# One transformer-like block on eight cores: a reordered start, first round, last round and final store

## What was changed

The w_in weights of the GLU are laid out and loaded in four pieces, one for each chunk, and the u weights are issued last. In the fill, products of the identity with itself, whose result is not used (`keep_warm`), are put between the first transposes, and the row for the gating bias is multiplied after the first transposes. In round 0 the first GLU chunk, the convolution weights `cw`, the halo products and the scaling of the next group's tiles stand in another order. In the last round FFN tiles 1 and 2 are scaled and transposed one GLU chunk later. The last tile's normalisation uses a square root on ScalarE and a reciprocal on VectorE in place of GpSimd's power, and VectorE scales both halves. The hunks left out declare semaphores, two statistics columns and the new weight views.

```diff
...
@@ -269,7 +273,7 @@
                         sp.wait_ge(s["p_sp"], 16)
                 sp.dma_start_transpose(out=out[:, :, 128 * j:128 * j + 128], in_=xs[n % 2]).then_inc(s[f"d_T{n % 2}"], 16)
-            sp.wait_ge(s["d_wb0"], 16)
+            sp.wait_ge(s["d_wb1"], 16)
             sp.wait_ge(s["a_sq1"], 4)
             for k in range(4):
                 load_x(4 + k)
@@ -293,17 +297,18 @@
                 store_h(g, 0)
                 if g == NG - 1:
                     transpose_tile(1 + NT)
-                    transpose_tile(1 + NT + 1)
                 store_h(g, 1)
                 if g < NG - 1:
                     for k in range(4):
                         sp.wait_ge(s["a_sq1"], tile_of(4 * g + k) + 1)
                         load_x(4 * g + 4 + k)
                 load_hs(g, 0)
+                store_h(g, 2)
+                if g == NG - 1:
+                    transpose_tile(1 + NT + 1)
+                store_h(g, 3)
                 if g == NG - 1:
                     transpose_tile(1 + NT + 2)
-                store_h(g, 2)
-                store_h(g, 3)
                 transpose_tile(1 + NT + 3 if g == NG - 1 else tile_of(4 * g + 4))
                 load_hs(g, 1)
                 if g < NG - 1:
@@ -359,16 +364,6 @@
                 gp.wait_ge(s["a_sq3"], t + 1)
                 rsqrt(r3[:, t:t + 1], ss3[:, t:t + 1], RMS_EPS, "g_r3")
-            def y_rsqrt_last():
-
-                gp.wait_ge(s["a_sq3"], NT)
-                gp.wait_ge(s["a_lh"], 1)
-                i = n_eps[0] % 2
-                gp.tensor_scalar(out=eps[i], in0=ss3[:, NT - 1:NT], scalar1=ss3h, scalar2=RMS_EPS, op0=ALU.add,
-                                 op1=ALU.add).then_inc(s["g_eps"], 1)
-                n_eps[0] += 1
-                gp.wait_ge(s["g_eps"], n_eps[0])
-                gp.tensor_tensor(out=r3[:, NT - 1:NT], in0=eps[i], in1=half, op=ALU.pow).then_inc(s["g_r3"], 1)
             def load_gate_up(p):
                 b, n, f0 = p % 2, PORTIONS[p], OFFS[p] * 1024
@@ -390,23 +385,24 @@
                     gp.wait_ge(s["p_dn"], 4 * NG * (p - 1))
                 gp.dma_start(out=wdb[b][:, 0:1024 * n], in_=wd_d[:, f0:f0 + 1024 * n]).then_inc(s[f"d_wd_{b}"], 16)
-            def load_win(q, lo, hi, done):
-                lo, hi = 4096 * q + lo, 4096 * q + hi
+            def load_win(lo, hi, done):
                 gp.dma_start(out=win_f[:, lo:hi], in_=win_d[:, lo:hi]).then_inc(s[done], 16)
             gp.memset(half, -0.5).then_inc(s["g_half"], 1)
             gp.wait_ge(s["g_half"], 1)
             gp.wait_ge(s["d_x0"], 16)
-            load_win(0, 0, 2048, "d_wv0")
+            load_win(8192, 10240, "d_wv0")
             x_rsqrt(0)
-            load_win(0, 2048, 4096, "d_wv1")
+            load_win(10240, 12288, "d_wv1")
             x_rsqrt(1)
-            load_win(1, 0, 4096, "d_wb0")
+            load_win(0, 2048, "d_wb0")
             x_rsqrt(2)
-            load_win(2, 0, 4096, "d_wb1")
+            load_win(2048, 4096, "d_wb1")
             x_rsqrt(3)
-            load_win(3, 0, 4096, "d_wu")
             x_rsqrt(4)
+            load_win(4096, 6144, "d_wb2")
+            load_win(6144, 8192, "d_wb3")
+            load_win(12288, 16384, "d_wu")
             for i in range(NG):
                 for j in range(4):
                     v_rsqrt(4 * i + j)
...
@@ -631,10 +625,11 @@
                 ins = pe.matmul(bank(4 + hf), lhsT=ones[0:1, :], rhs=g1row[0:1, 512 * hf:512 * hf + 512], start=True, stop=True)
             ins.then_inc(s["p_g"], 1)
             held[4] = held[5] = (s["v_grow"], 1)
-
-            pe.wait_ge(s["d_bs"], 16)
-            pe.matmul(bank(6), lhsT=ones[0:1, :], rhs=bsrow[0:1, :], start=True, stop=True).then_inc(s["p_bs"], 1)
-            held[6] = (s["a_bs"], 1)
+            def keep_warm(n):
+
+                for _ in range(n):
+                    pe.matmul(bank(7), lhsT=identb, rhs=identb.unsqueeze(1).broadcast_to([128, 4, 128]), start=True, stop=True)
+
             pe.wait_ge(s["v_small"], 1)
             def z_v_half(j, hf):
@@ -644,16 +639,24 @@
                     wait_bank(b)
                     pe.wait_ge(s["a_T"], j + 1)
                 for dc in range(4 * hf, 4 * hf + 4):
-                    ins = pe.matmul(bank(b), lhsT=xsT[0][:, dc, 128 * j:128 * j + 128], rhs=win[:, 0, dc, :],
+                    ins = pe.matmul(bank(b), lhsT=xsT[0][:, dc, 128 * j:128 * j + 128], rhs=win_v[:, dc, :],
                                     start=(dc == 0), stop=(dc == 7))
                 if hf == 1:
                     ins.then_inc(s["p_zv"], 1)
                     held[b] = (s["a_gv"], j + 1)
+            keep_warm(5)
             transposes(0, 0)
+
+            pe.wait_ge(s["d_bs"], 16)
+            pe.matmul(bank(6), lhsT=ones[0:1, :], rhs=bsrow[0:1, :], start=True, stop=True).then_inc(s["p_bs"], 1)
+            held[6] = (s["a_bs"], 1)
+            keep_warm(9)
             transposes(1, 1)
+            keep_warm(8)
+            transposes(2, 0)
+            keep_warm(4)
             z_v_half(0, 0)
-            transposes(2, 0)
             z_v_half(1, 0)
             transposes(3, 1)
             z_v_half(2, 0)
@@ -667,9 +670,8 @@
                 g = i - 1
                 if i == 0:
                     for k in range(4):
-                        if k == 2:
+                        if k == 3:
                             z_halo()
-                        if k == 3:
                             pe.wait_ge(s["v_ones"], 1)
                             pe.wait_ge(s["v_wst"], 2)
@@ -815,12 +817,12 @@
             act.activation(out=junk[:, 0:128], in_=ones, func=AF.Square, scale=1.0 / 32.0).then_inc(s["a_warm"], 1)
             last_square.append((s["a_warm"], 1))
             x_square(0)
-            act.wait_ge(s["p_bs"], 1)
-            act.copy(out=bsb, in_=bank(6).rearrange("p (h i) -> p h i", h=4)).then_inc(s["a_bs"], 1)
             x_square(1)
             evacuate(0, 0)
             x_square(2)
             evacuate(1, 1)
+            act.wait_ge(s["p_bs"], 1)
+            act.copy(out=bsb, in_=bank(6).rearrange("p (h i) -> p h i", h=4)).then_inc(s["a_bs"], 1)
             x_square(3)
             evacuate(2, 0)
             act.wait_ge(s["d_xh"], 16)
@@ -834,13 +836,12 @@
                     gelu_v(4 * i + j)
                 if i == 0:
                     for k in range(4):
-                        if k == 2:
+                        if k == 3:
                             act.wait_ge(s["p_zh"], 1)
                             act.activation(out=sigh, in_=bank(6, 128), func=AF.Tanh, scale=0.5).then_inc(s["a_thh"], 1)
                         tanh(glu_of(0, k), ZB_BANKS[k][0])
-                        if k >= 2:
-                            x_square(2 * k)
-                            x_square(2 * k + 1)
+                    x_square(4)
+                    x_square(5)
                 else:
                     tanh(glu_of(i, 0), ZB_BANKS[0][0])
                     for k in range(4):
@@ -856,6 +857,9 @@
                     tanh(glu_of(i, 3), ZB_BANKS[3][0])
                 for h in range(4):
                     gelu_u(i, h)
+                    if i == 0 and h == 0:
+                        x_square(6)
+                        x_square(7)
                     if 1 <= i < NG - 1:
                         x_square(4 * (i + 1) + h)
                 if i >= 1:
@@ -884,12 +888,15 @@
                     if c < 4 and NU - 5 <= ui - 1 < NU - 2:
                         y_square(4 * (ui - 1 - NU + 5) + c)
             for j in range(4):
+                if j == 2:
+                    act.wait_ge(s["a_sq3"], 1)
+                    act.activation(out=std, in_=ss3[:, 0:1], func=AF.Sqrt, scale=1.0).then_inc(s["a_std"], 1)
                 y_square(NT - 4 + j)
-            act.wait_ge(s["v_og"], 1)
-            act.wait_ge(s["g_r3"], NT)
-            act.activation(out=ot[3][:, 512:1024], in_=ot[3][:, 512:1024], func=AF.Identity,
-                           scale=r3[:, NT - 1:NT]).then_inc(s["a_oh"], 1)
-            act.wait_ge(s["a_oh"], 1)
+            act.wait_ge(s["a_lh"], 1)
+            act.wait_ge(s["v_eps"], 1)
+            act.wait_ge(s["a_std"], 1)
+            act.activation(out=std, in_=ss3h, func=AF.Sqrt, scale=1.0, bias=ss3e).then_inc(s["a_std"], 1)
+            act.wait_ge(s["v_out"], NT + 1)
             act.dma_start(out=y_v[:, NT - 1, 512:1024], in_=ot[3][:, 512:1024]).then_inc(s["d_yh"], 16)
...
@@ -1004,19 +1011,20 @@
                         s["v_acc"], 1)
             def output_last():
-
                 t = NT - 1
-                dve.wait_ge(s["d_y3"], 16 * (t // 4))
+                dve.wait_ge(s["a_sq3"], NT)
+                dve.tensor_scalar(out=ss3e, in0=ss3[:, t:t + 1], scalar1=RMS_EPS, scalar2=1.0, op0=ALU.add,
+                                  op1=ALU.mult).then_inc(s["v_eps"], 1)
+                output(NT - 2)
+                dve.wait_ge(s["a_std"], 2)
+                dve.reciprocal(out=r3[:, t:t + 1], in_=std).then_inc(s["v_r3"], 1)
```

(93 more changed lines are left out.)

## What the kernel has to compute

```python
xn = rms_norm(h, norm1_g)
z = jnp.einsum('bsd,de->bse', xn, w_in)
y_a = gmlp_spatial_gating(z[..., :1024], ...)
y_b = conformer_conv_module(z[..., 1024:], ...)
h = h + jnp.einsum('bse,ed->bsd', jnp.concatenate([y_a, y_b], axis=-1), w_out)
h = h + swiglu(rms_norm(h, norm2_g), w_gate, w_up, w_down)
return rms_norm(h, final_norm_g)
```

## The kernel as it stood

| what | value |
|---|---|
| median of 3 runs (lowest to highest) | 710.26 us (710.01 to 713.25) |
| profiled execution, its own time | 711.45 us |
| its span on the slowest core (core 0) | 709.9 us |
| spans of the eight cores | 702.9 to 709.9 us |
| TensorE (PE) busy | 681.6 us, 96% |
| VectorE (DVE) busy | 308.5 us, 43% |
| ScalarE (ACT) busy | 183.3 us, 26% |
| GpSimd (POOL) busy | 96.2 us, 14% |
| DMA, mean over the span | 86 GB/s |

### One profiled run, no edit

The page is one execution under the profiler, slowest core; times in us unless marked ns, Lnnn a source line. Parts: engine busy times, 40 slices in busy tenths (PEclk is TensorE's granted clock), DMA queues, the critical chain, the costliest instruction groups (busy, mean ns, idle before and its releaser), DMA issues.

```text
span 709.9 us, 11019 instructions; the slowest of 8 cores (702.9 to 709.9 us)
## 1 busy us (share of the span) xinstructions
PE 681.6 (96%) x3632; PEld 317.5 (45%) x3696; DVE 308.5 (43%) x371; ACT 183.3 (26%) x301; POOL 96.2 (14%) x216
## 2 busy tenths in 40 slices
PE   4998999999999999999999999999999999999995
PEld 1543544543544544444444444444444444444442
DVE  2477266265464254523323233233333333356535
ACT  4442553553353341111111111111111111123213
POOL 2322233233202310100100000100010000011102
PEclk9999999999999999999999999999999999999998
DMA  8988994397179754391640000730016300022212
GB/s 193 180 209 148 139 230 78 81 164 120 47 126 151 102 82 84 85 160 37 92 87 0 1 1 0 119 60 1 0 18 103 60 0 1 1 90 90 118 60 118
DMA packets 52184, 61.00 MB, mean 86 GB/s; under 512 B 32002, under 2 KB 42370, under 8 KB 51108
## 3 DMA queue, kind: packets, MB, share of 16 engines
q1 hardware_dynamic: 46340, 36.45, 22.7%
q0 software_dynamic: 5648, 23.60, 21.1%
q10 hardware_dynamic: 144, 0.26, 0.1%
HBM read 66.03 MB, written 10.52 MB: 108 GB/s over the span
## 4 chain that ended last, share of the span: by engine, by line
PE 77%; DMA 14%; issue 2%; SPq 2%; DVE 2%; ACT 1%; POOL 1%; POOLq 0%; DVEq 0%; ACTq 0%
PE psall L591 43%; PE psall L604 19%; DMA h_scratch<-arena 4%; PE psall L573 4%; PE psall L529 4%; DMA arena<-arena 4%; PE psall L471 2%; PE psall L619 2%; DMA arena<-w_in 2%; DMA arena<-x 2%; DMA arena<-h_scratch 2%; SPq L253 1%; PE psall L544 1%; PE psall L516 1%; DMA arena<-bsb 1%
## 5 line engine op out<-in xcount | busy, mean ns | idle before, releaser
L591 PE MATMUL psall<-arena 128*128 128x512 bf16 x1379 | 314.3, 379 | 2.6 <-DMA arena<-w_up 0.7
L591 PEld LDWEIGHTS psall<-arena 128*128 128x128 bf16 x1408 | 137.5, 98 | 167.2 <-issue 2.0
L604 PE MATMUL psall<-arena 128*128 128x512 bf16 x627 | 148.5, 379 | 0.7
L983 DVE TENSOR_TENSOR arena<-arena,psall 128x512 bf16<-128x512 f32 x88 | 60.5, 688 | 191.5 <-PE psall L591 183.6
L812 ACT ACTIVATE arena<-psall 128x512 f32<-128x512 f32 x88 | 52.2, 595 | 315.9 <-PE psall L591 315.9
L989 DVE TENSOR_TENSOR arena<-arena,psall 128x1024 f32<-128x1024 f32 x72 | 88.0, 1222 | 84.1 <-PE psall L604 84.1
L604 PEld LDWEIGHTS psall<-arena 128*128 128x128 bf16 x640 | 62.5, 98 | 75.8 <-issue 0.5
L729 ACT ACTIVATE arena<-arena 128x1024 bf16<-128x1024 f32 (+2 forms) x50 | 52.0, 1040 | 104.1 <-DVE arena L975 43.6
L332 POOL TENSOR_SCALAR arena<-arena 128x1 f32<-128x1 f32 (+1 forms) x80 | 23.8, 298 | 274.4 <-ACT arena L729 206.5
L471 PE MATMUL psall<-arena 128*128 128x512 bf16 x248 | 56.1, 379 | 0.4
L573 PE MATMUL psall<-arena 128*128 128x512 bf16 x251 | 55.6, 379 | 0.3
(11 more groups left out here) (72 smaller groups left out, 316.5 us busy)
## 6 DMA issues: line engine op xcount, KB each, us to landing
arena<-h_scratch SPq DMA_DIRECT2D x32, 270.0 KB, 8.3
arena<-x SPq DMA_DIRECT2D x16, 512.0 KB, 10.2
y<-arena SPq DMA_DIRECT2D x15, 512.0 KB, 2.6
arena<-w_gate POOLq DMA_DIRECT2D x9, 512.0 KB, 8.5
arena<-w_up POOLq DMA_DIRECT2D x9, 512.0 KB, 12.6
arena<-w_in POOLq DMA_DIRECT2D x3, 1024.0 KB, 18.5
arena<-w_down POOLq DMA_DIRECT2D x3, 1024.0 KB, 8.8
arena<-w_down POOLq DMA_DIRECT2D x2, 1280.0 KB, 19.6
```

What stands on the lines that cost most here:

```text
L591: ins = pe.matmul(bank(bk), lhsT=wt[:, 1024 * c + 128 * dc:1024 * c + 128 * dc + 128], rhs=hnT[g][:, dc, :], start=(dc == 0), stop=(dc == 7))
L604: ins = pe.matmul(bank(bk + hf), lhsT=actT[ui % 2][:, c, 128 * j:128 * j + 128], rhs=wdb[p % 2][:, 1024 * c + 512 * hf:1024 * c + 512 * hf ...
L983: dve.tensor_tensor(out=actT[ui % 2][:, c, :], in0=sl[m % 2], in1=bank(PU_BANKS[m % 2]), op=ALU.mult).then_inc(s["v_act"], 1)
```

## Measured

The kernel needs nearly the same time, 0.36% more.

The changed kernel takes 713.19 us (median of 15 runs) against 710.26 us (15 runs). The ratio is 1.0036, with a 95% interval of 1.0027 to 1.0045: about 2.6 us slower. Two of the 15 executions of the changed kernel had one die slowed (735.1 and 755.5 us): a median here is over all executions, a ratio over the others alone. Its profiled execution took 712.99 us, with a span of 710.9 us on core 6, the slowest; the eight spans lie between 703.1 and 710.9 us.

What follows compares the result with a forecast made beforehand. TensorE was taken to bound the kernel, with only fill, waits for the first convolution and tail able to give time. +2 - 0.3 - 1 = +0.7 us, less a little, gave 710.5 us, range 707.0 to 713.5.

Steps and rivals of the forecast that it cites:

- Round 0: First round: about 2.5 us more TensorE stall; the next group's last scaling and the convolution's input load about 2 us later.
- The build of the convolution weights as the first reason of that stall: Round 0: VectorE's 4.42 us weight build, now between the first and second GLU product, named first for 2.5 us more stall.
- Fill, "ends 1 to 1.5 us earlier": Kernel start: after 26 dummy products, z_v starts later, near 18.9 us, but at full rate, and ends 1 to 1.5 us earlier.
- The strongest way to be faster: Round-0 products slip into VectorE's gaps, the fill's 1.5 us survives, the convolution loses its wait and slow clock: 706 us.
- Last round, "0.3 us at most": Last round: GLU products go ahead of two scalings, so stores leave earlier; worth 0.3 us at most.
- Tail, "1 us earlier": Kernel end: square root and reciprocal replace GpSimd's power, VectorE does both halves; last store near 705.7, 1 us earlier.
- The sum: Whole kernel: +2 - 0.3 - 1 = +0.7 us, less a little for possibly overestimated round-0 stalls, giving 710.5 us.
- the +2: Fill and round 0 together: everything from the convolution's input load on moves about 2 us later, despite the earlier start.

## Review

### Why the prediction was partly right

The prediction's range, 707.0 to 713.5 us around 710.5, holds the measured 713.19 us, but near its upper end. It put the chance of a move within 0.5% highest, and the move was 0.36%.

**Main cause.** Two parts of the change made the kernel slower: the new order of round 0, and nearly as much the dummy products of the fill, whose result is not used. Eight kernels were traced: the two compared and six in which parts of the change were undone or made alone. In the four with the new order, TensorE needed 18.6 to 20.8 us, core by core, from the first GLU product to the first u product; in the four with the old order, 16.5 to 17.3 us. Changed alone, the order took the kernel from 710.99 to 715.31 us (ratio 1.0066, from only four executions); undone alone, it brought the changed kernel from a ratio of 1.0036 to 1.0003. Without the dummy products alone the ratio was 1.0007, and with neither part 0.9974.

**Round 0.** The prediction expected 2.5 us more stall of TensorE there, and the last scaling of the next group's tiles, and the loads behind it, about 2 us later. It was right in mechanism, and right in the size of the stall: the third GLU chunk waits 0.78 us and the bias product 1.43 us on all eight cores, and the stretch from the first GLU product to the first u product grew by 2.6 us on six of them. The delay behind it was undersized. The first u product came 3.3 us later on the median core, the last scaling and the loads of the convolution's input 4.2 us, and the first convolution product 3.1 us. Two things were left out. The fill gave nothing of the earlier start that was set against the stall. And the stall itself can cost clock: on two of the eight cores TensorE's granted clock fell to 0.50 behind the 1.4 us wait, and the next GLU chunk took 4.97 and 4.83 us instead of 3.62, so that the stretch grew by 4.3 us there. The Trainium skill, "TensorE: Matmul & The Clock Gate", Part 1, says that the default state is the slow one and that activity releases it; the traces agree on the two levels.

**The build of the convolution weights as the first reason of that stall.** Mostly wrong. With this 4.42 us step of VectorE alone put back, the kernel took 712.68 us (ratio 1.0042), and the stretch to the first u product was shorter by only about 0.3 us on the median core. The wait before the bias product only went from 1.4 to 1.0 us. What is left of it stands behind the halo products, placed directly ahead of a step that needs their bank, which the prediction named second. The prediction's other statement, that taking the build from its later place frees nothing that TensorE waits for, agrees with this run.

**Fill, "ends 1 to 1.5 us earlier".** This is the step that failed. It supposed that the dummy products would be done and the fast rate reached when the first weight product could start, near 18.9 us. In the trace of the slowest core they kept 0.43 us each up to 16.6 us, so a fixed number of them took longer than the idle time that they were to fill. On the median core the first weight product started at 20.1 us instead of 17.3, and the first GLU product at 28.2 us instead of 27.9. Without the dummy products the latter started at 26.9 us. So a gain of about 1 us was there in the rest of the new fill, and the dummies took it back. They also spread the cores: 25.9 to 29.3 us with them, 26.2 to 27.3 without. In the kernel with old round 0 and dummies, one core had risen to the fast rate by 11 us, and its GLU products began at 24.9 us. The metric is the slowest core. Averaged over the executions behind the ratios, the slowest core's span is 711.3 us in the changed kernel and 709.5 without the dummies; the fastest core's is 702.8 and 703.7. So the late cores pay, and what the early ones win doesn't show in the metric. With round 0 undone as well, the dummies cost as much (ratio 1.0003 with them, 0.9974 without), but the convolution starts at nearly the same time (64.4 and 64.2 us): by which path they cost there stays open. The same section of the Trainium skill says that the number of slow products at a kernel's start differs from run to run; the traces show this from core to core.

**The strongest way to be faster.** The prediction made it depend on the fill's gain living on to the convolution. In the kernel with old round 0 and no dummies the first GLU product started 1.3 us earlier than in the kernel before, and the convolution at 64.2 us instead of 64.4: that gain was lost on the way.

**Last round, "0.3 us at most".** Too small. The wait of about 0.84 us before the convolution's second transposes in round 3 is gone, and one of 0.37 us in the gating is new. From the first w_out product of round 2 to that of round 3 it takes 53.7 or 53.8 us on the median core of the five kernels with the new last round and 54.5 or 54.6 in the three with the old: 0.8 us, where 0.3 was forecast.

**Tail, "1 us earlier".** Right: 7.7 us from the last product to the end with the old tail, 6.6 with the new, in every kernel.

**The sum.** The prediction added +2 for fill and round 0 together, -0.3 for the last round and -1 for the tail, and took a little off. Four kernels with the new last round and tail form a square: the ratio was 0.9974 with neither the new round 0 nor the dummies, 1.0003 with the dummies, 1.0007 with the new round 0 and 1.0036 with both. Read so, the new round 0 costs 0.33% (2.3 us) with the dummies and without them, the dummies 0.29% (2.1 us) either way, and the rest gains 0.26% (1.85 us), about the 1.9 us by which last round and tail were shorter. So the +2 stood for some 4.4 us. It was too small because the fill lost 2 us where a gain was counted on. That the last round gave 0.5 us more than forecast helped to keep the time in the range, and that is luck. The shares are not known closely: each ratio has an interval of 0.1 to 0.2% to either side, and made alone on the kernel before, the new round 0 cost 0.66% (interval 0.41 to 0.92) and the new fill, with its moved bias row, 0.13%.

### What to carry to other kernels

A step that needs a bank back must not stand directly behind the products that fill it: keep another chunk of products between them, as the old order did. Dummy products did not pay here, since they ended after the real work could have started; count them at the slow rate, 0.43 us here, and look at the spread over the cores, since the slowest sets the time. When a change bundles several parts, price each stage by the distance between two landmarks (here 16.5 against 19.1 us on most cores): it split the eight kernels into two clear groups where the whole time did not.

### What was not expected of the hardware

- In the fill the granted clock reads 1.00 for core 6 from 8 to 17 us, while products of 512 columns take 0.41 to 0.46 us, the pace of 1.2 GHz (512 / 1.2 GHz = 0.43 us). Their durations show the slow rate and the record doesn't.
- When the rate rises differs widely between cores that run the same program: by 11.0 us on one core, and near 16.6 us on another, at nearly the same work. In the four kernels with the dummies, nine of them in a row took 2.12 us on 9 of the 32 traced cores, and 3.46 to 4.02 us on the others.
- A wait of only 1.4 us, behind halo products of 32 columns, was followed by the low granted clock on two of eight cores (0.50 from 45 to 47 us on core 6) and by 1.35 us of extra time for the next 16 products. Over the four kernels with the new round 0, 6 of the 16 cores with a wait of 1.4 us show this, and none of the 16 with a wait of 1.0 us.
